# Combining the experts' down products: one fp32 product on whole values in place of two one-pass products on a high and a low part

**Trace summary.** How to read it: one execution, slowest core, us unless ns; L and a number is a source line. 1 busy time by engine, 2 the same in 40 slices (tenths; PEclk the granted TensorE clock), 3 DMA queues, 4 the chain that set the end, 5 groups by cost and what they waited for, 6 DMA issues and landing times.

```text
span 1472.3 us, 20876 instructions
## 1 busy us (share of the span) xinstructions
PE 1379.7 (94%) x8358; PEld 786.9 (53%) x8358; DVE 540.8 (37%) x1072; ACT 366.5 (25%) x625; POOL 214.4 (15%) x198
## 2 busy tenths in 40 slices
PE   6999899998896899999999999999999999999996
PEld 5874697896685444443543444435434444354343
DVE  4899710415413523322323223223232232232325
ACT  3010168565555211111102111111021111110212
POOL 2000356576684100000000000000000000000000
PEclk9999999999998899999999999999999999999998
DMA  8433444334357599999999999999999999999993
GB/s 208 170 115 114 144 175 144 126 131 168 115 214 300 243 422 427 427 426 423 428 426 427 425 428 426 426 424 427 427 427 423 427 426 426 426 427 428 427 423 136
DMA packets 80682, 484.19 MB, mean 329 GB/s; under 512 B 17393, under 2 KB 17474, under 8 KB 46210
## 3 DMA queue, kind: packets, MB, share of 16 engines
q1 hardware_dynamic: 79842, 481.28, 80.1%
q10 hardware_dynamic: 672, 2.10, 0.4%
q0 software_dynamic: 128, 0.26, 0.1%
HBM read 481.53 MB, written 2.10 MB: 328 GB/s over the span
## 4 chain that ended last, share of the span: by engine, by line
PE 58%; DMA 21%; DVE 3%; ACT 2%; issue 1%; POOL 0%; DVEq 0%; ACTq 0%
PE ps L1750 22%; DMA ring<-in_expert_w_dram 21%; PE ps L1413 11%; PE ps L1768 9%; PE ps L1728 6%; PE ps L1758 3%; PE ps L1779 2%; PE ps L1780 1%; PE ps L1740 1%; ACT reg_t L786 1%; DVE reg_e L1074 0%; PE ps L1678 0%; DVE reg_y L1036 0%; ACT reg_d L785 0%; DVE reg_x L1356 0%
## 5 line engine op out<-in xcount | busy, mean ns | idle before, releaser
L1750 PE MATMUL ps<-ring,reg_y 128*64 128x512 f32 x1056 | 240.1, 598 | 31.6 <-DMA ring<-in_expert_w_dram 31.6
L1750 PE MATMUL ps<-reg_e,reg_y 128*64 128x512 f32 x1056 | 234.6, 593 | 0.8 <-DVE reg_y L1274 0.8
L1768 PE MATMUL ps<-ring,reg_y 128*64 128x512 f32 x1056 | 233.5, 595 | 0.8 <-DVE reg_y L1289 0.8
L528 POOL TENSOR_TENSOR w_lo<-ring,w_hi 128x512 fp32r<-128x512 f32 x144 | 183.6, 1303 | 90.8 <-ACT w_hi L585 89.1
L1295 DVE TENSOR_TENSOR y_lo_t<-ps,y_hi_t 64x512 fp32r<-64x512 f32 x132 | 90.9, 689 | 213.0 <-ACT y_hi_t L815 211.7
L1750 PEld LDWEIGHTS ps<-ring,reg_y 128*64 128x64 f32 x1056 | 70.6, 136 | 183.3 <-issue 128.8
L815 ACT ACTIVATE y_hi_t<-ps 64x512 fp32r<-64x512 f32 x132 | 78.1, 591 | 335.0 <-PE ps L1768 332.6
L1750 PEld LDWEIGHTS ps<-reg_e,reg_y 128*64 128x64 f32 x1056 | 74.6, 137 | 154.7 <-issue 143.4
L1768 PEld LDWEIGHTS ps<-ring,reg_y 128*64 128x64 f32 x1056 | 72.9, 137 | 134.7 <-issue 132.0
L1304 DVE TENSOR_TENSOR reg_x<-ps,reg_x 128x512 f32<-128x512 f32 x136 | 87.3, 684 | 121.6 <-PE ps L1780 121.6
L1285 DVE TENSOR_SCALAR reg_y<-ps,lamv 128x512 f32<-128x512 f32 x33 | 24.8, 751 | 256.4 <-PE ps L1750 256.4
(11 more groups left out here) (355 smaller groups left out, 1507.8 us busy)
## 6 DMA issues: line engine op xcount, KB each, us to landing
ring<-in_expert_w_dram SPq DMA_DIRECT2D x132, 2048.0 KB, 22.5
reg_e<-in_expert_w_dram SPq DMA_DIRECT2D x66, 2048.0 KB, 23.6
ring<-in_w_in_dram SPq DMA_DIRECT2D x20, 2048.0 KB, 8.0
ring<-in_w_out_dram SPq DMA_DIRECT2D x8, 2048.0 KB, 8.0
reg_x<-in_x_dram SPq DMA_DIRECT2D x4, 1024.0 KB, 8.4
out_dram<-reg_x SPq DMA_DIRECT2D x4, 512.0 KB, 2.7
reg_e<-in_ssm_w_glu_dram ACTq DMA_DIRECT2D x1, 1024.0 KB, 5.9
reg_d<-in_final_norm_g_dram ACTq DMA_DIRECT2D x1, 1024.0 KB, 4.7
```

The costliest lines, as they stand in the source:

```text
L528: G.tensor_tensor(w_lo[:, i % BUFS, :], unit(u % SLOTS_A)[:, c, :], w_hi[:, i % BUFS, :], ALU.subtract).then_inc(row_lo, 1)
L1750: last = M(psb[m][64 * i:64 * i + 64, :], xeT[:, cc, 64 * q:64 * q + 64], unit(s)[:, c, :], start=cc < 2, stop=cc >= DC - 2)
L1768: last = M(psb[3 + i // 2][64 * (i % 2):64 * (i % 2) + 64, :], hT[:, 2 * half + f, :], unit2(s)[:, f, 512 * i:512 * i + 512], start=half = ...
```

**Timings so far.**

| | before |
|---|---|
| median of 3 runs | 1475.35 us (1474.34 to 1475.4) |
| profiled execution: time, span | 1474.14 us, 1472.3 us |
| PE busy | 1379.7 us (94%) |
| VectorE (DVE) busy | 540.8 us (37%) |
| ScalarE (ACT) busy | 366.5 us (25%) |
| chain of work that ended last | PE 58%, DMA 21%, DVE 3%, ACT 2% |
| HBM read | 481.53 MB |
| granted TensorE clock, mean | 0.985 |

**Computes.**

```python
def hierarchical_moe(xn, rg_w, rg_b, re_w, re_b, w1, w3, w2):
    ...
    gate = jnp.sum(jax.nn.one_hot(expert_id, N_EXPERTS, dtype=f32) * e_w[..., None], axis=1)
    h = jax.nn.silu(jnp.einsum('td,edf->tef', t, w1)) * jnp.einsum('td,edf->tef', t, w3)
    h = h * gate[:, :, None].astype(h.dtype)
    y = jnp.einsum('tef,efd->td', h, w2)
    return y.reshape(bsz, seq, d)
```

**Patch.** The down product is copied once, as whole fp32 values, by the four ScalarE copies. The four VectorE subtractions for each expert go, with the low tile and its semaphore. The selection matrix is fp32, and each of the eight products of `combine` is one fp32 product where there were two fp32r ones. The waits for the low part become waits for the copies.

```diff
-        selT = nc.alloc_sbuf_tensor_at("selT", [P, T], R, offset=reg_y_at + 4 * 3584)
-        y_hi_t = nc.alloc_sbuf_tensor_at("y_hi_t", [P, D], R, offset=reg_d_at + 4 * 4096)
-        y_lo_t = nc.alloc_sbuf_tensor_at("y_lo_t", [P, D], R, offset=reg_d_at + 4 * 6144)
+        selT = nc.alloc_sbuf_tensor_at("selT", [P, T], F, offset=reg_y_at + 4 * 3584)
+        y_t = nc.alloc_sbuf_tensor_at("y_t", [P, D], F, offset=reg_d_at + 4 * 4096)
...
-                    A.activation(y_hi_t[64 * q:64 * q + 64, 512 * k:512 * k + 512],
-                                 psb[3 + k // 2][64 * (k % 2):64 * (k % 2) + 64, :], cp).then_inc(e_yhi, 1)
+                    A.activation(y_t[64 * q:64 * q + 64, 512 * k:512 * k + 512],
+                                 psb[3 + k // 2][64 * (k % 2):64 * (k % 2) + 64, :], cp).then_inc(e_y, 1)
...
-            def v_down(n_, q):
-                for k in range(4):
-                    v.wait_ge(e_yhi, n_ * 4 + k + 1)
-                    w = slice(512 * k, 512 * k + 512)
-                    last = V.tensor_tensor(y_lo_t[64 * q:64 * q + 64, w], psb[3 + k // 2][64 * (k % 2):64 * (k % 2) + 64, :],
-                                           y_hi_t[64 * q:64 * q + 64, w], ALU.subtract)
-                last.then_inc(e_ylo, 1)
...
-                    M(psb[6 + k % 2][:, :], selT[:, b * P:b * P + P], y_hi_t[:, w], start=True, stop=False)
-                    M(psb[6 + k % 2][:, :], selT[:, b * P:b * P + P], y_lo_t[:, w], start=False, stop=True).then_inc(e_comb, 1)
+                    M(psb[6 + k % 2][:, :], selT[:, b * P:b * P + P], y_t[:, w], start=True, stop=True).then_inc(e_comb, 1)
...
-                    pe.wait_ge(e_ylo, n0)
+                    pe.wait_ge(e_y, (n0) * 4)
...
-                    pe.wait_ge(e_ylo, n0 + 1)
+                    pe.wait_ge(e_y, (n0 + 1) * 4)
...
-            pe.wait_ge(e_ylo, extra + NE)
+            pe.wait_ge(e_y, (extra + NE) * 4)
```

More of the change, by code:

```diff
@@ L330, in build @@
         e_h = sem("e_h")
-        e_yhi = sem("e_yhi")
-        e_ylo = sem("e_ylo")
+        e_y = sem("e_y")
         e_comb = sem("e_comb")
@@ L1327, in v_items @@
                 v_select(i_, n0 + nq, nq)
-                v_down(n0, 0)
                 if nq == 2:
@@ L1333, in v_items @@
                 v_gates(i_ + 1)
-                if nq == 2:
-                    v_down(n0 + 1, 1)
             v_items(0, 0, QE, first=True)
```

**Estimate beforehand.** The stream bounds the kernel before, TensorE the changed one: 56 us of added products less 31.6 us of filled waits leave 24 to 25 us; with small end effects +25 us, so 1500 us, range 1491 to 1508.

**Effect.** The edit cost 0.58% of the run time.

The changed kernel takes 1483.68 us (median of four executions; 1482.04 to 1484.13) against 1474.84 us of the kernel before, measured again: 8.8 us more, a ratio of 1.0058 with a 95% interval of 1.0044 to 1.0072. So it is slower, as forecast, but by a third of the forecast 25 us.

The account below looks back on a forecast made before the run.

Parts of the forecast that it names:

- which engine binds: In the mixture the weight stream sets the pace, TensorE some 4% behind; the added work makes TensorE the bound.
- the size of the slack: TensorE's waits for weight units before up products, 31.6 us over the whole kernel, which added work fills free.
- the price of the product: In combine, a 512-column fp32 product costs TensorE 0.91 us, making 3.5 us more for each set of eight.
- behind the stream: In the last combine set, about 1.5 us more for products, while one subtraction of about 0.7 us goes.
- The longer last set: In the last combine set, 0.91 us products outrun 0.68 us additions, costing about 1.5 us more.
- The removed subtractions: Ahead of the last combine set, one VectorE subtraction of about 0.7 us leaves the chain.
- VectorE otherwise off the path: Apart from the last set, VectorE's removed subtractions and shorter hand-over save nothing, since TensorE waits for neither.
- two large terms: Inside the stream, 16 combine sets add 56 us and waits swallow 31.6 us, leaving 24 to 25 us.
- The strongest way to the other side: Combine's fp32 product costs at most 0.70 us, 17 sets add about 31 us, time stays 1475 us; chance of same 0.03.

**Why the forecast had the direction and missed the size.**

The main cause: one fp32 product of 512 columns costs TensorE about 0.86 us where two one-pass products cost 0.47, so a set of eight costs 3.12 us more, and 16 sets add 50 us inside the mixture. There TensorE had been waiting for weights for 39.8 us in all. The added work filled these waits to the last and stuck out by 10 us; TensorE became the bound at 59.04 us for a pair of experts. With the weight stream cut to 3/4, the kernel before fell to 1434.6 us and the changed kernel stayed at 1482.8 us: before, the stream was the bound; after, TensorE.

- **Held: which engine binds.** The forecast said that TensorE was a few per cent behind the stream, that the added work would fill the waits first, and that TensorE would be the bound afterwards. In the trace its busy time in 60 us went from 57.5 to 60, and no wait for a unit was left. The distance was 5.3% (55.92 us for a pair against the stream's 59.03), where the busy time had suggested 4%.
- **Failed: the size of the slack.** The forecast took the 31.6 us of idle time that the page shows in front of the up products for all that could be filled. It was 39.8 us: the kernel before took 924.4 us from the first up product to the last pair's last down product, and 884.6 us with the lighter stream. The 26 waits are shown with about 1.2 us each, and the time lost comes to about 1.5 for each. TensorE's bars lie over each other (32 records of up products show 7.04 us where the next work can begin after 6.86), and idle time is counted from the end of the last bar. In 12 pairs a third wait, inside a stretch of up products, shows no idle time at all. The Trainium skill says in "TensorE: Matmul & The Clock Gate", section "Step-by-step: what each phase is for", that the drain of one matmul overlaps the fill of the next; records of 592 ns that begin 429 ns apart agree with it.
- **Failed: the price of the product.** The forecast took 0.91 us from an fp32 group's busy time over its count. In an undisturbed stretch of that same group 16 records take 3.45 us from start to start of the next work (59.95 to 63.40 us, rows below), so 0.43 us for a product of 256 columns and 0.86 for 512; the busy time had also counted the long bar at the end of each stretch (3.62 us here) and a part at the lower clock level of 1.2 GHz (granted 0.50 from 174.6 to 177.9 us, after TensorE had stood idle for 3.94 us). No scaling was needed: the mixer of the kernel before has fp32 products of this very shape. There a stretch of 16 records takes 7.07 us to the next work and one of 8 records 3.64, so four products take 3.43 us, 0.86 each. A group of two combine products went from 1.12 to 1.91 us, not to 2.0, and a set cost 3.12 us and not 3.5: 50 us in place of 56. The Trainium skill, "FP8 and Floating Point Precision", section "TensorE Precision Notes", gives a true FP32 product four passes; 0.86 us against 0.235 for a one-pass product agrees, at 3.7 times.
- **Failed in size, small: behind the stream.** The longer last set came as forecast, at 1.8 us (1.5 forecast). The removed subtractions were to save 0.7 us, one of four; they saved 2.0, since the last gather's copies stood behind all four on VectorE's queue. With the subtractions kept beside the fp32 product, these 2.0 us came back in the trace and nothing else moved in the mixture.
- **Held: VectorE otherwise off the path.** Its busy time fell by 81 us (540.8 to 459.5); the pairs take the same 931.5 us with the subtractions and without.

The rows of the kernel before for the price of an fp32 product, first with 256 columns, then with 512 (start, length, work; two records for each product):

```profile
59.95 3.62 PE L1437 MATMUL ps<-ring 128*128 128x256 f32 x16
63.40 0.27 PE L1396 MATMUL ps<-ident,reg_d 128*128 128x128 f32 x1
...
112.88 3.70 PE L1433 MATMUL ps<-ring 128*128 128x512 f32 x8
116.52 1.06 PE L1494 MATMUL ps<-reg_x,crT 128*32 128x256 f32 x8
117.50 7.13 PE L1433 MATMUL ps<-ring 128*128 128x512 f32 x16
124.57 1.13 PE L1481 MATMUL ps<-reg_y,reg_x 32*128 32x256 f32 x8
```

The forecast took the difference of two large terms, 56 - 31.6 us, and gave it a range of 8 or 9 us on each side. Errors of 6 and 8 us in the terms, both to the same side, took 14 of the 24 us. The strongest way to the other side named in the forecast, waits that swallow everything, was thus nearer than its chance said, though it had been tied to a product below 0.70 us and not to a larger slack.

**What to carry to other kernels.**

Work added to an engine that is almost as slow as the stream costs only what sticks out of its waits; measure both start to start, from a stretch with the wait against the same stretch without it, since idle time next to overlapping bars is a lower bound. Take the price of an instruction from its pitch, the time from one start to the next, in an undisturbed stretch and not from busy time over count; look first for the same shape elsewhere in the kernel. Where the result is a small difference of two such terms, each gets its own error before a range is given.

**What the runs showed of the hardware that was not expected.**

The DMA engines' share and rate do not tell who binds: 1.01 and 426 GB/s with the stream as the bound and 1.01 and 426 GB/s with TensorE as the bound; what differed on the pages of the two profiles was TensorE's wait for units (31.6 us, then none) and the median time of a unit of the ring from issue to landing (22.5 us, then 13.5). The lighter stream settled it (0.82 and 316 GB/s at the same 931.49 us). A wait can also leave no idle time at all: before the first of the two waits of a pair, 32 up-product records show one bar of 7.23 us where they take 7.04 undisturbed, and the weight loads show a wait for a unit in the middle of it.
